# A hybrid trunk layer on 8 cores: block 0's second up-product input on VectorE alone, block 1's preparation one pair earlier

## The edit

The scale and shift of block 0's even chunks move from ScalarE to VectorE, with `xn_of` of the next chunk put ahead of them. ScalarE's output norm factor of block 1 (`rp_of(1, 1)`) moves from group 23 to group 17 of the output projection. Block 1's residual moves up from pairs 0 and 1 to "before pair 0" and pair 0, its squares from pairs 1 to 3 to pairs 0 and 1, its `pre` sums from behind pairs 2 and 3 to behind pairs 1 and 2, and `rn_of`, `xn_of` and `u_of` from pairs 3 and 4 to pairs 2 and 3. Block 2's stay where they were.

```diff
 # TensorE, up
-                            if b == 0 and k % 2 == 1:
+                            if b == 0:
                                 e.wait_ge(DV.sem, DV["u", s, 0, k])
...
-                    if q in (2, 8):
-                        pre(s, 1 + q // 6, 0, 4)
-                    if q == 3:
+                    if q == 1:
+                        pre(s, 1, 0, 4)
+                    if q == 2:
                         pre(s, 1, 4, 8)
+                    if q == 8:
+                        pre(s, 2, 0, 4)
 # ScalarE, up
-                    if q < 12:
-                        nb = 1 + q // 6
-                        cuts = (0, 4, 8, 8)
-                        if 1 <= q % 6 <= 3:
-                            sqx_of(s, nb, cuts[q % 6 - 1], cuts[q % 6])
-                        if q % 6 == 3:
-                            rn_of(s, nb)
-                            u_of(s, nb, range(0, 4))
-                        if q % 6 == 4:
-                            u_of(s, nb, range(4, 8))
+                    if q in (0, 7):
+                        sqx_of(s, 1 + q // 6, 0, 4)
+                    if q in (1, 8):
+                        sqx_of(s, 1 + q // 6, 4, 8)
+                    if q in (2, 9):
+                        rn_of(s, 1 + q // 6)
+                        u_of(s, 1 + q // 6, range(0, 4))
+                    if q in (3, 10):
+                        u_of(s, 1 + q // 6, range(4, 8))
 # ScalarE, out_proj
                         if g == 16:
                             rn_of(2, 0)
-                            e.wait_ge(DV.sem, DV["acoef", 2])
-                        if g in (17, 18, 19, 20):
-                            u_of(2, 0, [2 * g - 34])
+                        if g == 17:
+                            rp_of(1, 1)
                         if g == 23:
-                            rp_of(1, 1)
                             rp_of(1, 2)
 # VectorE, up
-                    if q < 12:
-                        nb = 1 + q // 6
-                        if q % 6 == 0:
-                            x_of(1, nb, range(0, 4), yc)
-                        if q % 6 == 1:
-                            x_of(1, nb, range(4, 8), yc)
-                        if q % 6 == 3:
-                            xn_of(s, nb, range(0, 8))
+                    if q == 0:
+                        x_of(1, 1, range(4, 8), yc)
+                    if q == 6:
+                        x_of(1, 2, range(0, 4), yc)
+                    if q == 7:
+                        x_of(1, 2, range(4, 8), yc)
+                    if q in (2, 9):
+                        xn_of(s, 1 + q // 6, range(0, 8))
 # VectorE, before up
+            xn_of(2, 0, [0])
             for c in range(8):
-                xn_of(2, 0, [c])
-                if c % 2 == 1:
-                    e.wait_ge(DV.sem, DV["xn", 2, 0, c])
-                    e.tensor_scalar(out=uB[0][:, c, :], in0=xt[:, 1, :], scalar1=acoef[:, 2, 2 * c:2 * c + 1],
-                                    scalar2=modT[:, 2, 2 * c:2 * c + 1], op0=ALU.mult, op1=ALU.add).then_inc(DV.sem, DV("u", 2, 0, c))
+                if c < 7:
+                    xn_of(2, 0, [c + 1])
+                e.wait_ge(DV.sem, DV["xn", 2, 0, c])
+                e.tensor_scalar(out=uB[0][:, c, :], in0=xt[:, c % 2, :], scalar1=acoef[:, 2, 2 * c:2 * c + 1],
+                                scalar2=modT[:, 2, 2 * c:2 * c + 1], op0=ALU.mult, op1=ALU.add).then_inc(DV.sem, DV("u", 2, 0, c))
+            x_of(1, 1, range(0, 4), ycM)
             up(ycM)
```

More of the change, by code:

```diff
@@ L1241, in xn_of @@
                     dst = xt[:, c % 2, 0:hi - lo]
-                    if c >= 2 and s == 2 and b == 0 and c % 2 == 1:
+                    if c >= 2 and s == 2 and b == 0:
                         e.wait_ge(DV.sem, DV["u", s, b, c - 2])
@@ L1245, in xn_of @@
                         e.wait_ge(AC.sem, AC["u", s, b, c - 2])
-                    elif b == 1 and s == 2 and c == 1:
-                        e.wait_ge(DV.sem, DV["u", s, 0, 7])
+                    elif b == 1 and s == 2:
+                        e.wait_ge(DV.sem, DV["u", s, 0, c + 6])
                     elif b > 0:
```

## The computation

```python
sh, sc, gt = smg(1)
...
x = x + gt * rmsnorm(mix_out, ln_post[1])

sh, sc, gt = smg(2)
u = rmsnorm(x, ln_pre[2]) * (1.0 + sc) + sh
x = x + 0.5 * gt * rmsnorm(swiglu(u, f2u, f2d), ln_post[2])
...
def swiglu(u, w_up, w_down):
    a, b = jnp.split(u @ w_up, 2, axis=-1)
    return (jax.nn.silu(a) * b) @ w_down
```

## Where the time went without the edit

| what | us |
|---|---|
| time, median of 3 runs (lowest, highest) | 933.5 (932.74, 934.3) |
| time of the profiled execution | 935.58 |
| span of its slowest core (core 4) | 934.0 |
| spans of the eight cores | 925.9 to 934.0 |
| TensorE matmuls, busy | 872.3 (93%) |
| VectorE, busy | 377.4 (40%) |
| ScalarE, busy | 422.6 (45%) |
| share of TensorE in the chain that ended last | 82% |
| idle of TensorE before L479 (the "a" halves), of it until ScalarE's scale and shift at L887 | 3.7, 3.5 |

### One profiled run, no edit

The page is one execution under the profiler, slowest core; times in us unless marked ns, Lnnn a source line. Parts: engine busy times, 40 slices in busy tenths (PEclk is TensorE's granted clock), DMA queues, the critical chain, the costliest instruction groups (busy, mean ns, idle before and its releaser), DMA issues.

```text
span 934.0 us, 16401 instructions; the slowest of 8 cores (925.9 to 934.0 us)
## 1 busy us (share of the span) xinstructions
PE 872.3 (93%) x5862; PEld 477.8 (51%) x5862; DVE 377.4 (40%) x679; ACT 422.6 (45%) x734; POOL 40.7 (4%) x77
## 2 busy tenths in 40 slices
PE   2799999999999979999999997988999999999995
PEld 0347555555444654455555564443465555554455
DVE  0256522222115457717756473447522122111247
ACT  4043422222225656866888885776621111112332
POOL 3000000000000020000000000000000000000000
PEclk9999999999999999999999998999999999999998
DMA  9987787865801098256020229140074603540013
GB/s 186 183 191 108 130 125 123 148 111 97 132 0 45 3 155 172 80 102 125 2 46 2 47 36 156 37 78 14 0 136 92 124 13 63 102 85 1 23 68 136
DMA packets 19855, 81.17 MB, mean 87 GB/s; under 512 B 4160, under 2 KB 6592, under 8 KB 12992
## 3 DMA queue, kind: packets, MB, share of 16 engines
q0 software_dynamic: 12512, 68.23, 42.3%
q1 hardware_dynamic: 6864, 11.50, 3.4%
q10 hardware_dynamic: 400, 0.39, 0.1%
HBM read 132.60 MB, written 10.49 MB: 153 GB/s over the span
## 4 chain that ended last, share of the span: by engine, by line
PE 82%; DMA 5%; ACT 5%; DVE 4%; issue 3%; POOL 0%; DVEq 0%; ACTq 0%; POOLq 0%
PE ps L604 23%; PE ps L507 20%; PE ps L489 9%; PE ps L479 9%; PE ps L783 5%; PE ps L752 4%; DMA ring<-wmod 3%; PE ps L677 3%; PE ps L767 3%; DMA ring<-wv 2%; PE ps L436 2%; PE ps L698 1%; ACT R L1127 1%; DVE SC L1250 1%; ACT R L887 1%
## 5 line engine op out<-in xcount | busy, mean ns | idle before, releaser
L604 PE MATMUL ps<-R,ring 128*128 128x512 bf16 (+1 forms) x1248 | 230.1, 343 | 0.0
L507 PE MATMUL ps<-R,ring 128*128 128x512 bf16 (+2 forms) x1056 | 199.6, 351 | 6.3 <-DMA ring<-up 4.7
L604 PEld LDWEIGHTS ps<-R,ring 128*128 128x128 bf16 x1248 | 121.6, 98 | 103.5 <-issue 0.2
L507 PEld LDWEIGHTS ps<-R,ring 128*128 128x128 bf16 x1056 | 104.1, 99 | 95.6 <-issue 12.1
L479 PE MATMUL ps<-R,ring 128*128 128x512 bf16 (+1 forms) x528 | 107.5, 344 | 3.7 <-ACT R L887 3.5
L489 PE MATMUL ps<-R,ring 128*128 128x512 bf16 (+1 forms) x528 | 107.0, 345 | 0.0
L970 ACT ACTIVATE SC<-ps 128x512 bf16<-128x512 f32 (+1 forms) x72 | 37.7, 524 | 130.8 <-PE ps L604 124.9
L942 ACT ACTIVATE SC<-ps 128x512 f32<-128x512 f32 (+1 forms) x66 | 34.6, 525 | 129.4 <-PE ps L479 124.8
L1357 DVE TENSOR_TENSOR R<-ps,SC 128x512 bf16<-128x512 f32 (+1 forms) x66 | 39.8, 602 | 131.9 <-PE ps L489 122.6
L479 PEld LDWEIGHTS ps<-R,ring 128*128 128x128 bf16 x528 | 51.3, 98 | 48.6 <-issue 5.8
L489 PEld LDWEIGHTS ps<-R,ring 128*128 128x128 bf16 x528 | 51.8, 98 | 44.2 <-issue 1.3
(11 more groups left out here) (140 smaller groups left out, 738.0 us busy)
## 6 DMA issues: line engine op xcount, KB each, us to landing
ring<-up POOLq DMA_DIRECT2D x22, 1024.0 KB, 13.3
ring<-wmod POOLq DMA_DIRECT2D x18, 1024.0 KB, 14.9
ring<-dn POOLq DMA_DIRECT2D x8, 1408.0 KB, 11.7
yT<-xTs SPq DMA_DIRECT2D x17, 256.0 KB, 2.1
xTs<-xT POOLq DMA_DIRECT2D x4, 1024.0 KB, 27.2
ring<-wc POOLq DMA_DIRECT2D x4, 768.0 KB, 18.4
vout<-R SPq DMA_DIRECT2D x10, 256.0 KB, 3.0
kT<-R SPq DMA_DIRECT2D x8, 256.0 KB, 3.6
```

The costliest lines, as they stand in the source:

```text
L507: return e.matmul(bank(3 * half + q % 3, 258 if ext else NB[b]), lhsT=w[:, k, col:col + 128], rhs=uE[:, k, :] if ext else uB[b][:, k, :], ...
L604: mm = e.matmul(bank(g % 3, n), lhsT=w[:, k, col:col + 128], rhs=rhs[b][:, k, :], start=(k == 0), stop=(k == nk - 1))
```

## Expected

TensorE was taken to bound the kernel, standing still for block 1's late input. Pair 6 ending near 652 instead of 657.69 was to gain 5 to 5.8 us through to the end, giving 928.4 us, range 926.0 to 931.0.

## On the chip

The kernel now needs 0.67% less time.

| | before | after |
|---|---|---|
| time, median (lowest, highest) | 933.12 us (931.4, 934.3) | 926.74 us (926.58, 928.28) |
| ratio after / before, 95% interval | | 0.9933 (0.992 to 0.9945) |
| time of the profiled execution | 935.58 us | 926.73 us |
| spans of the eight cores | 925.9 to 934.0 us | 915.9 to 925.2 us |
| from block 0's root to the end of the core, mean of 8 cores (range) | 320.42 us (318.86 to 321.51) | 313.87 us (313.73 to 314.08) |

The account below looks back on a forecast made before the run.

Parts of the forecast that it names:

- Pair 6 loses 5.0 us, partly to waits, partly to slower matmuls: Pair 6, first of block 1, took 8.44 us against pair 5's 3.46: waits for ScalarE's scale and shift, then slower matmuls.
- Block 0's chain on VectorE alone takes about 10 us, and pair 0 starts about when it did: From 615.60, eight products (0.64 us each) and eight scale-and-shifts (0.55 us) leave the last chunk ready near 625.7.
- Block 1's residual ends near 637, the root starts near 638.4: Eight residual chunks (10.9 us) and one gate product on VectorE; ScalarE's root then starts near 638.4 instead of 642.62.
- A new wait of 1.7 us behind pair 2 and a short one behind pair 1: TensorE pays for block 1's earlier root with about 1.7 us behind pair 2 and a short wait behind pair 1.
- 1.1 us that fall away behind pair 3: TensorE drops 1.1 us of waits behind pair 3, set against the new waits; pair 3 starts near 638.0.
- A gain of 5 to 5.8 us; the shift reaches the end, block 2's waits stay: Pair 6 ends near 652 against 657.69; the rest of the up product, bound by TensorE, carries the shift on.
- The other side: Pair 0's chunk-by-chunk start and pair 2's wait lower TensorE's clock, slowing several pairs and later prefetches: about 936 us; slower, chance 0.03.

## Afterwards

### Why the prediction came out right

The prediction said 928.4 us, in a range of 926.0 to 931.0; measured were 926.74 us, near the lower end. The direction and the mechanism were right, the gain was put too small: 5.1 us below the 933.5 us from which it started, against 6.4 us measured.

The main cause: TensorE stood in pair 6, the first pair of block 1, until block 1's input was ready, and that input hangs on the moment at which ScalarE starts block 1's reciprocal root. On cores with the full clock, pair 7 starts 13.98 to 14.01 us after that moment in every kernel that was traced for it: with the root 28.54 us after block 0's (before), 27.04, 25.73, 24.59 and 23.69 us (after). The change moves the root up by 4.85 us, and with the clock up pair 7 moves by 4.84 us. That also holds after the change, where pair 6 still waits 0.31 us for its last chunk. Besides, seven of the eight cores before ran matmuls at the lower clock behind the waits of pair 6, and none does so there after the change; from block 0's root to the end that is worth 1.46 of the 6.55 us.

Point by point:

- *Pair 6 loses 5.0 us, partly to waits, partly to slower matmuls.* Right for the core that was read, but one of the terms that were put too small: the loss was taken from one core, where the slowed matmuls cost about 1.1 us in pair 6. On the eight cores pair 6 took 7.36 to 9.22 us, 8.67 us in the mean, with its chunks ready at the same times; the spread is how long the clock stayed down, and on three cores the slow matmuls reach into pair 7 (3.84 to 4.21 us instead of 3.45). With 16 matmuls that nothing reads put into those waits, and nothing else changed, pair 6 took 7.36 to 7.39 us on every core and the mean from block 0's root to the end fell by 1.46 us. So of the 6.55 us about 5.1 us are waits and 1.46 us clock.
- *Block 0's chain on VectorE alone takes about 10 us, and pair 0 starts about when it did.* It took 9.7 us. Pair 0's first matmul came 9.25 us after block 0's root instead of 11.27, and pair 1 started 1.4 us earlier than before: better than forecast.
- *Block 1's residual ends near 637, the root starts near 638.4.* On before's clock (the trace after runs 2.71 us ahead at block 0's root) it ended at 633.64 + 2.71 = 636.4 and the root started at 635.07 + 2.71 = 637.8. This step carried the forecast.
- *A new wait of 1.7 us behind pair 2 and a short one behind pair 1.* 1.4 us behind pair 2; behind pair 1 there was none (pair 2 started 4.33 us after pair 1, as where the four sums wait for nothing). Against it the prediction set 1.1 us that fall away behind pair 3, from the two longest waits there; by the starts of the pairs it was 1.45 us, so the wait only moved one pair up. Pair 3 started at 637.5 on before's clock, where 638.0 was forecast.
- *A gain of 5 to 5.8 us; the shift reaches the end, block 2's waits stay.* On core 4 it was 5.92 us at pair 7 and 6.09 us at the end, a little above these bounds, and the 5.1 us that went into the time were taken from near the lower one. Of block 2's waits, the one of 0.36 us in its first pair fell to about 0.1 us, as in each kernel with block 0's input on VectorE alone; why is open.
- The other side, that the chunk-by-chunk start of pair 0 and the wait behind pair 2 lower the clock, at 936 us, did not come: no matmul of an "a" half took more than 0.38 us on any of the eight cores, and the granted clock was 1.00 in both stretches. The 936 us came from no row.

The parts. Moving only block 1's preparation up by one pair brought 5.6 of the 6.55 us from root to end (time ratio 0.9947); moving only block 0's input to VectorE brought 1.8 us from root to end in the mean, but nothing in the time of the slowest core (ratio 0.9999). With the 16 extra matmuls in both kernels, that half brought 1.8 us from root to end in the mean and 4.0 us in the time. Putting the second four sums back behind pair 3, a change of one line, gave back 3.3 of the 6.55 us (time ratio 0.9966): the root then starts 2.0 us later, pair 7 with it, and the clock falls again on five of eight cores.

On the clock, the two levels are plain in the windows: 0.50 right behind the waits of pair 6 on core 4 before, 1.00 on core 5, and 1.00 in pair 6 on all eight cores after. Eight matmuls of a "b" half took 3.62 us at the lower level and 1.89 us at the upper. The Trainium skill, "TensorE: Matmul & The Clock Gate", Part 1, says that the clock gate has two states, 1.2 and 2.4 GHz; these windows agree.

On the root, a table load of 1.28 us stands ahead of block 1's Ln and none between Ln and Exp, so the chain pays it once, and once more when Silu returns (at 641.97 us on core 4 after). The Trainium skill, "ScalarE: Activation LUTs", section "Table sets: the hidden batching unit", says that ln and exp share one set and need one load; the trace agrees.

What stays open: why the slowest core, with block 0's input alone moved to VectorE, lay farther above the mean (4.8 us) than before (3.7 us), and why one core in eight kept its clock through the same waits. The fall of the clock in pair 6 need not be the reason for the first: with the extra matmuls that held the clock up in the kernel before, the slowest core lay 4.7 us above the mean.

### What to carry to other kernels

When an engine that bounds the kernel stands at the first use of a new block, follow the block's input back to the operation that no later step can make up for, and move that one: here each microsecond at ScalarE's root was a microsecond at TensorE, for as long as TensorE still waited for the block's last chunk. Moving the sums one pair up cost TensorE nothing, because the wait of 1.4 us ahead of the root moved up with them. Count a wait with what it does to the clock behind it, on all cores rather than on the profiled one, because the loss differed by core. And when a part is tried alone, compare from a point just ahead of the edit to the end, core by core; the slowest core's time can hide a gain that every core has.

### What the runs showed of the hardware that was not expected

- Equal waits, unequal clock: in the kernel before, TensorE waited 1.99, 0.33, 0.62 and 0.33 us for block 1's last four chunks, with single matmuls between. On one core the clock stayed up through all four; on the other seven, whose chunks came at the same times, matmuls slowed in or right behind these waits (the eight of pair 6's "b" half took 2.8 to 3.6 us instead of 1.89, at a granted clock of 0.50 on core 4), and pair 6 took 8.4 to 9.2 us instead of 7.36.
- Sixteen matmuls into a bank that nothing reads, in those waits, kept the clock up on all eight cores and made the kernel a little faster (ratio 0.9987, 0.9976 to 0.9998; 1.46 us in the mean from block 0's root to the end), although TensorE had more to do.
